# A decoder block's mixer: chunk inversion on four array quarters, weight splits awaited piece by piece, work moved at the head and in the last round

## The chip, the cores and the metric

The kernel runs on one core of a Trainium2 chip. The time is the device time of one launch in microseconds: the median of several runs, and for a profile the time of the one execution that was profiled.

## The reference

A decoder block for 256 tokens of width 1024, all in fp32. Two token mixers read the same normalised input: gated linear attention (4 heads) and RWKV-7 (16 heads of 64). Their outputs are gated, merged and projected; then each token goes to 4 of 32 experts.

```python
h = rms_norm(x, norm_mix_g)
z_gla, z_rwkv, z_gate = split(h @ w_in)             # 1024 -> 8448 columns
y_a, y_b = gla_branch(z_gla), rwkv7_branch(z_rwkv)  # causal recurrences over the tokens
g_a, g_b = split(sigmoid(z_gate))
x = x + (g_a * (y_a @ w_branch_a) + g_b * (y_b @ w_branch_b)) @ w_out
x = x + moe_ffn(rms_norm(x, norm_ffn_g))            # top 4 of 32 experts, each 1024 -> 2048 -> 1024
return rms_norm(x, norm_final_g)
```

The RWKV recurrence per head is S = S diag(w) + (S a) b^T + v k^T, y = S r. The kernel computes it by chunks of 64 tokens, for which a 64 x 64 triangular matrix is inverted per chunk and head.

## The kernel before, in words

**Stages.** The head normalises x and turns it into hT_hi and hT_lo, two parts of each value, with the features on the partitions. Then come the low-rank projections and the projections of round 0, four mixer rounds (`round_`, four heads of RWKV and a quarter of GLA each), the branch products (line 1975), the output projection (line 2012), routing, and the 32 experts (lines 2094 and 2139). The experts' weights, 2 MB and 1 MB a transfer, go into buffers that share their space with the mixer's, and SP issues them once yA and yB, the mixers' results, are complete.

**A projection** (`project`, line 1610) multiplies a weight block of 1024 x 256. Six blocks belong to a round: rk, rr, rv, qk, gv, og (`ROUND`). SP loads a block into one of three slots of `wring`; ACT writes its high part `w_hi` (`split_hi`, two buffers); POOL subtracts and writes `w_lo` in four instructions of two k each (`split_lo`, line 696), except for rk and rv of round 0, which DVE does in one (line 1361). TensorE then does three products per k: hi by hi, lo by hi, hi by lo (line 1634, or 1632 where the result has the tokens on the other side). Each block has two tiles j, each tile eight k. `await_lo` (line 474) makes the tile wait for the whole of `w_lo` ahead of its first product. The gates (ga, gb) are not split: they are multiplied in plain fp32 once `whole` says that hT has been put together (`join`, line 481: half by POOL, half by DVE).

**Order.** Projections of the next round stand between the steps of the present one as filler. `pieces` (line 81) lays the tiles of rounds 1 to 3 and of the gates, 416 pieces of one k, out over named points of the rounds; `STEPS` says how many pieces each point takes, and the last point of the last round takes what is left over. A round has the points in the order of `POINTS`: transposes ("tr"), the score matrices ("L", "LL", "X"), the inversion ("i2" to "i32"), then the state updates of four chunks ("pt", "s0", "u1" to "u3") and the outputs ("y"). Every engine has its own instruction list in program order, and they meet by semaphores. `fill_order` gives each product its PSUM bank in turn. In POOL's list a round is: gv and og of the next round, `inverses_start` (copies of the identity into T and G, which waits for the round's last use of them, PT), [the join, in round 2], rk, rr, rv of the round after, `gla_end`, qk, `rwkv_end` of this round, `bonus`.

**Inversion.** For the levels 2, 4, 8, 16 and 32 TensorE makes Z = N T, then T' = G Z and G' = Z G, for two halves `hh` of four heads' matrices, and the two 64-row halves h of the array work side by side, each from its own 64 partitions. `product` (line 1765) does one half of the heads, 8 matmuls of 64 x 64 x 64. ACT copies Z out of PSUM, DVE merges the blocks of T and G under masks with `copy_predicated` (line 1283).

```python
def product(name, hh, left, right):
    begin(name)
    for i in range(4 * hh, 4 * hh + 4):
        for h in range(2):
            last = pe.matmul(view(name, 4, CH)[tok[h], i - 4 * hh, :], mats[left][tok[h], i, :],
                             mats[right][tok[h], i, :], start=True, stop=True)
    end(last, name)
```

**The end of a round.** `y_sums` and `y_back` (line 1690) normalise the RWKV output; `rwkv_end` on POOL then makes yB. `y_back` of one round stands in the next round, between the steps "LK" and "L"; that of the last round stands alone, and the branch products wait behind it for yA and yB.

Of the kernel before, what the change touches and what calls it, by code (L numbers as in the profile page):

```python
# [57 lines left out]
POINTS = ("prep", "tr", "L", "LL", "X", "i2", "i4", "i8", "i16", "i32", "pt", "s0", "u1", "s1", "u2", "s2", "u3", "y")  # L58
STEPS = (
# [8 lines left out]
LAST_BANKS = (6, 1)  # L68

# [11 lines left out]
def pieces():  # L81
# [4 lines left out]
    for it in range(ITERS):  # L86
        for point, count in zip(POINTS, STEPS[it]):
            if (it, point) == (ITERS - 1, POINTS[-1]):
                count = len(tiles) * KD - at
# [13 lines left out]
def fill_order():  # L103
# [26 lines left out]
    for it in range(ITERS):  # L130
# [19 lines left out]
        for lev in LEVELS[1:]:  # L150
            order.extend(("Z", it, lev, hh) for hh in range(2))
            more(f"i{lev}")
            for hh in range(2):
                if lev != LEVELS[-1]:
                    order.append(("T", it, lev, hh))
                order.append(("G", it, lev, hh))
# [14 lines left out]
        order.extend([("U", it, 2, 0), ("U", it, 2, 1)])  # L171
        more("u2")
        order.append(("S", it, 2))
        z(("ns", it))
# [8 lines left out]
        z(("vs", it))  # L183
    z(("vb", ITERS - 1))
    for m in range(KD):
        z(("ba", m))
        z(("bb", m))
# [23 lines left out]
def bass_hybrid_gla_rwkv7_moe_block(  # L211
# [8 lines left out]
    with ExitStack() as ctx:  # L220
# [293 lines left out]
        def _(sp):  # L514
            sp.dma_start(xs[:, :, :], x[0].rearrange("(a p) d -> p a d", p=P)).then_inc(x_in, 16)
            rows = [
                (R_MIXG, 8, norm_mix_g[0]), (R_W0, 8, rwkv_w0[0]), (R_A0, 8, rwkv_a0[0]), (R_KK, 8, rwkv_k_k[0]),
                (R_KA, 8, rwkv_k_a[0]), (R_RK, 8, rwkv_r_k[0].rearrange("h n -> (h n)")), (R_LNW, 8, rwkv_ln_w[0]),
                (R_LNB, 8, rwkv_ln_b[0]), (R_MU, 26, rwkv_mu[0]), (R_GB, 4, gla_gate_bias[0]), (R_NG, 2, gla_norm_g[0]),
                (R_FFN, 8, norm_ffn_g[0]),  # L520
            ]
            for r0, n, src in rows:
                sp.dma_start(prow[r0:r0 + n, :], src.rearrange("(r c) -> r c", c=P)).then_inc(rows_in, 16)
# [104 lines left out]
        def _(pool):  # L628
# [109 lines left out]
        def _(act):  # L738
# [20 lines left out]

            act.wait_ge(x_in, 16)  # L760
# [6 lines left out]
            act.wait_ge(rstd_ready, 1)  # L767
            act.activation(xn[:, 0, :], xs[:, 0, :], ACT.Copy, scale=stat[:, 4:5]).then_inc(xn_ready, 1)
# [104 lines left out]
            def round_(it):  # L873
# [72 lines left out]
                y_root(it)  # L946

# [20 lines left out]
            y_rstd_back(ITERS - 1)  # L968

# [72 lines left out]
        def _(dve):  # L1042
# [27 lines left out]
            dve.tensor_scalar(xn[:, 1, :], xs[:, 1, :], stat[:, 5:6], None, ALU.mult).then_inc(xn_ready, 1)  # L1070
# [181 lines left out]
            def round_(it):  # L1252
# [5 lines left out]
                if it:  # L1258
                    y_rstds(it - 1)
                for kind, strict, incl in (("B", "N", "Mrb"), ("K", "Lak", "Mrk")):  # L1260
                    for hh in range(2):
# [3 lines left out]
                        link(dve.tensor_tensor(mats[strict][:, i4, :], view(name, 4, 2, CH)[:, :, 0, :], four(below[:, :]), ALU.mult))  # L1265
                        drains(dve.tensor_tensor(mats[incl][:, i4, :], view(name, 4, 2, CH)[:, :, 1, :], four(upto[:, :]),
                                                 ALU.mult), name)
                dve.wait_ge(eye_ready, 2 * (it + 1))
                for hh in range(2):
                    name = ("LL", it, hh)  # L1270
                    i4 = slice(4 * hh, 4 * hh + 4)
                    await_filled(dve, name)
                    link(dve.copy_predicated(mats["G"][:, i4, :], four(up8[:, 0, :]), mats["N"][:, i4, :]))
                    drains(dve.copy_predicated(mats["T"][:, i4, :], four(low8[:, 0, :]), view(name, 4, CH)), name)
                products, moved = gla_products(it), shift_steps(n) if n else iter(())
                for lev, nth in zip(LEVELS[1:], range(len(LEVELS))):
                    for hh in range(2):
# [22 lines left out]
                if n:  # L1300
                    key_rstds(n)
                gla_state(it, 0)
# [7 lines left out]
                if it + 2 == ITERS:  # L1310
                    join(dve, 1)
                if n:
                    normalise(n)
                update(it, 2)
                halves_of = second_half(n) if n else iter(())
# [5 lines left out]
                await_drained(dve, ("ns", it))  # L1321
# [918 lines left out]
```

## Time and profile before

| what | us |
| --- | --- |
| median of 3 runs | 1493.51 (1490.66 to 1494.28) |
| the profiled execution | 1492.24 |
| its span | 1489.9 |
| TensorE busy | 1338.8 (90%) |
| VectorE busy | 484.6 (33%) |
| ScalarE busy | 315.2 (21%) |
| GpSimd busy | 187.4 (13%) |
| first branch product | starts at 442.23 |
| first expert product | starts at 544.14 |

PE is TensorE, DVE VectorE, ACT ScalarE, POOL GpSimd, and SP issues the large transfers. Times in the profile count from the start of the span. In a row of the timeline the first number is the start, the second how long it lasted, and the brackets at the end hold the idle time ahead of it and what ended that. A multiplication of two fp32 operands leaves two records, so x16 stands for 8 such matmuls; those on fp32r parts leave one.

### The profile page before, as it was taken

The page shows a single profiled execution, that of the slowest core. Times are in us where ns is not written, and L with a number is a line of the kernel's source. Part 1 is how long each engine was busy: PE and PEld are TensorE (multiplying, and loading weights), DVE is VectorE, ACT ScalarE, POOL GpSimd, SP SyncE. Part 2 cuts the span into 40 slices and gives each one's busy share as a digit, 9 for nine tenths or more (in the row PEclk, how much of TensorE's full clock was granted, in tenths as well). Part 3 has the DMA queues.
Part 4 walks back from the last instruction along what each step waited for, and adds up shares of the span by engine and source line. Part 5 has one row for each costly group of instructions (what it writes and reads, how often), then busy time and mean ns, then how long its engine had stood idle before and what let it go on. Part 6 is the DMA issues. An engine that isn't in the chain of part 4 may idle for free.

```text
span 1489.9 us, 23264 instructions
## 1 busy us (share of the span) xinstructions
PE 1338.8 (90%) x9559; PEld 742.3 (50%) x9559; DVE 484.6 (33%) x987; ACT 315.2 (21%) x571; POOL 187.4 (13%) x169
## 2 busy tenths in 40 slices
PE   4989999989979999999899988988999899889986
PEld 4978788877868863333333323323333233323332
DVE  5646565654301132232222222221222122213222
ACT  4553546545120031011010001000100010001001
POOL 2663554712020000000000000000000000000000
PEclk8999999999989999999999999999999999999998
DMA  5431212211236979999999999999999999999993
GB/s 174 142 114 59 86 59 86 87 58 58 72 128 244 331 287 411 389 427 426 426 423 427 426 425 423 427 426 423 424 426 427 424 425 427 426 423 425 426 426 144
DMA packets 92277, 457.65 MB, mean 307 GB/s; under 512 B 7451, under 2 KB 57731, under 8 KB 59411
## 3 DMA queue, kind: packets, MB, share of 16 engines
q1 hardware_dynamic: 92179, 456.19, 76.0%
q8 instruction: 81, 1.33, 0.4%
q14 instruction: 17, 0.14, 0.0%
HBM read 455.12 MB, written 1.05 MB: 306 GB/s over the span
## 4 chain that ended last, share of the span: by engine, by line
PE 48%; DMA 39%; DVE 7%; issue 2%; ACT 2%; POOL 1%; SPq 0%; DVEq 0%; PEldq 0%
DMA w1s<-in_expert_w_dram 39%; PE pair L2094 15%; PE bank L1634 7%; PE bank L2139 4%; PE pair L1634 4%; PE bank L1975 2%; PE pair L1975 2%; PE pair L1770 1%; PE bank L1770 1%; PE bank L2012 1%; PE pair L2012 1%; PE bank L2057 1%; POOL w_lo L696 1%; DVE u L1103 1%; PE bank L2090 1%
## 5 line engine op out<-in xcount | busy, mean ns | idle before, releaser
L2094 PE MATMUL pair<-w1s,xg 128*64 128x512 f32 x2048 | 483.3, 607 | 72.1 <-DMA w1s<-in_expert_w_dram 62.1
L2094 PEld LDWEIGHTS pair<-w1s,xg 128*64 128x64 f32 x2048 | 141.1, 137 | 351.7 <-issue 252.5
L2139 PE MATMUL bank<-w2s,actT 128*64 128x512 f32 x1024 | 227.0, 595 | 0.0
L2139 PEld LDWEIGHTS bank<-w2s,actT 128*64 128x64 f32 x1024 | 70.7, 137 | 139.9 <-issue 139.9
L696 POOL TENSOR_TENSOR w_lo<-wring,w_hi 128x512 fp32r<-128x512 f32 (+1 forms) x96 | 126.2, 1348 | 90.3 <-ACT w_hi L758 90.3
L1492 DVE TENSOR_SCALAR ehot<-headones,same 128x128 fp32r<-128x128 f32 x33 | 9.4, 286 | 391.8 <-PE pair L2094 391.8
L1538 DVE TENSOR_TENSOR xs<-xs,pair 128x512 f32<-128x512 f32 x124 | 79.4, 681 | 114.5 <-PE pair L2181 114.5
L1005 ACT ACTIVATE work<-work 128x512 f32<-128x512 f32 x32 | 20.2, 632 | 452.0 <-DVE work L1513 452.0
L1503 DVE SCALAR_TENSOR_TENSOR eo_lo<-bank,slot_gate,eo_hi 128x512 fp32r<-128x512 f32 x32 | 24.0, 750 | 192.4 <-ACT eo_hi L1014 192.4
L1014 ACT ACTIVATE eo_hi<-bank,slot_gate 128x512 fp32r<-128x512 f32 x32 | 22.0, 688 | 288.3 <-PE bank L2139 288.3
L1634 PE MATMUL bank<-hT_hi,w_hi 128*128 128x256 f32 x184 | 59.2, 322 | 16.2 <-POOL w_lo L696 11.7
L1634 PE MATMUL bank<-hT_hi,w_lo 128*128 128x256 f32 x184 | 55.3, 301 | 0.0
L1634 PE MATMUL bank<-hT_lo,w_hi 128*128 128x256 f32 x184 | 54.9, 299 | 0.0
L2057 PE MATMUL bank<-sel,h_hi 128*128 128x256 f32 x140 | 39.3, 311 | 12.6 <-PE pair L2094 11.9
L2057 PEld LDWEIGHTS bank<-sel,h_hi 128*128 128x128 f32 x140 | 28.3, 202 | 41.1 <-issue 40.2
L1634 PEld LDWEIGHTS bank<-hT_hi,w_hi 128*128 128x128 f32 x184 | 38.5, 209 | 20.5 <-issue 14.7
L758 ACT ACTIVATE w_hi<-wring 128x2048 fp32r<-128x2048 f32 (+1 forms) x26 | 47.9, 1845 | 3.6 <-DMA wring<-in_w_in_dram 3.6
L1634 PE MATMUL pair<-hT_hi,w_hi 128*128 128x256 f32 (+1 forms) x160 | 46.7, 292 | 1.3 <-POOL w_lo L696 1.3
L1634 PE MATMUL pair<-hT_hi,w_lo 128*128 128x256 f32 (+1 forms) x160 | 45.2, 283 | 0.0
L1634 PE MATMUL pair<-hT_lo,w_hi 128*128 128x256 f32 (+1 forms) x160 | 44.7, 279 | 0.0
L1634 PEld LDWEIGHTS bank<-hT_lo,w_hi 128*128 128x128 f32 x184 | 38.7, 210 | 0.5 <-issue 0.5
L1634 PEld LDWEIGHTS bank<-hT_hi,w_lo 128*128 128x128 f32 x184 | 38.3, 208 | 0.0
(443 smaller groups left out, 1830.3 us busy)
## 6 DMA issues: line engine op xcount, KB each, us to landing
w1s<-in_expert_w_dram SPq DMA_DIRECT2D x128, 2048.0 KB, 24.4
w2s<-in_expert_w_dram SPq DMA_DIRECT2D x124, 1024.0 KB, 23.1
wring<-in_w_in_dram SPq DMA_DIRECT2D x29, 1024.0 KB, 5.3
wring<-in_w_in_dram SPq DMA_DIRECT2D x8, 512.0 KB, 4.7
wring<-in_w_branch_a_dram SPq DMA_DIRECT2D x4, 1024.0 KB, 6.4
wring<-in_w_branch_b_dram SPq DMA_DIRECT2D x4, 1024.0 KB, 5.3
wring<-in_w_out_dram SPq DMA_DIRECT2D x4, 1024.0 KB, 7.8
w2s<-in_expert_w_dram SPq DMA_DIRECT2D x2, 2048.0 KB, 21.1
```

The costliest lines, as they stand in the source:

```text
L696: pool.tensor_tensor(lo[:, k:k + 2, :], slot[:, k:k + 2, :], hi[:, k:k + 2, :].bitcast(F32), ALU.subtract).then_inc(w_lo_ready, 1)
L758: act.activation(hi, slot, ACT.Copy).then_inc(w_hi_ready, 1)
L1014: act.activation(eo_hi[:, :], banks[5][:, :], ACT.Copy, scale=slot_gate[:, 0:1]).then_inc(eo_hi_ready, 1)
L1503: dve.scalar_tensor_tensor(out=eo_lo[:, :], in0=banks[5][:, :], scalar=slot_gate[:, 0:1], in1=eo_hi[:, :].bitcast(F32), op0=ALU.mult, op1= ...
L1538: return dve.tensor_tensor(acc[:, n, 512 * h:512 * h + 512], acc[:, n, 512 * h:512 * h + 512], banks[bank + h][:, :], ALU.add)
L1634: last = pe.matmul(o, w[:, k, cols], h[:, k, :], start=first, stop=end_)
L1770: last = pe.matmul(view(name, 4, CH)[tok[h], i - 4 * hh, :], mats[left][tok[h], i, :], mats[right][tok[h], i, :], start=True, stop=True)
L1975: last = pe.matmul(view(name, T), w[:, k, P * (m % 2):P * (m % 2) + P], src[:, k, :], start=(k == 0), stop=(k == KD - 1))
L2012: last = pe.matmul(view(name, T), gates[:, k, P * tt:P * tt + P], w[:, k, :], start=(k == 0), stop=(k == KD - 1))
L2057: last = pe.matmul(o[:, k, :], h[:, tt, f0:2 * P * part + 2 * P:2], sel[:, tt, :, :].rearrange("p e s -> p (e s)"), start=(tt == 0 and h i ...
L2094: last = pe.matmul(banks[1 + j // 2][64 * (j % 2):64 * (j % 2) + 64, :], x[:, k, :], w1s[:, k, 512 * j:512 * j + 512], start=False, stop=( ...
L2139: last = pe.matmul(banks[5][64 * dh:64 * dh + 64, :], actT[:, 2 * q + b, 64 * half:64 * half + 64], w2[:, f, 512 * dh:512 * dh + 512], sta ...
```

## The change

The diff has these parts, cut to their core:

- *Points and loads.* Two new points, "vs" (behind the sums of y) and "vb" (behind the last `y_back`); "prep" takes 57 pieces instead of 48; in round 3 6 and 16 pieces stand at "vs" and "vb". The sum stays 416. Other tiles thereby fall on other points: rk2 begins at "pt" of round 0 (before at "s0"), qk2 at "u3" of round 0 (before at "tr" of round 1), gv2 at "LL" of round 1 (before at "i4"), gv3 at "X" of round 2 (before at "i4").
- *Waits by piece.* A tile waits for `w_hi` ahead of its first product, and for each pair of k of `w_lo` only ahead of the product that reads it. DVE's two splits come in four pieces too.
- *Head.* The twelve small row transfers go from SP's queue to ACT's, behind a table load for Sqrt; DVE scales both halves of xn; TensorE does 10, 6 and 4 matmuls on the identity in three places.
- *Inversion.* N for the second half of the heads is computed with its rows in the other half of the partitions (the new product "LN", 8 matmuls); Z and T of both halves of the heads are done in one loop over all four quarters. Each level then waits for both halves.
- *Orders.* The join of round 2 comes earlier on POOL and DVE; `gla_sums` and its followers one point earlier; DVE's GLA products one per level instead of two; branch a no longer waits for yB.

```diff
-POINTS = ("prep", "tr", "L", "LL", "X", "i2", "i4", "i8", "i16", "i32", "pt", "s0", "u1", "s1", "u2", "s2", "u3", "y")
+POINTS = ("prep", "tr", "L", "LL", "X", "i2", "i4", "i8", "i16", "i32", "pt", "s0", "u1", "s1", "u2", "s2", "u3", "y", "vs", "vb")
 STEPS = (
-    (48, 4, 4, 4, 2, 5, 5, 5, 5, 5, 6, 8, 8, 8, 8, 6, 6, 4),
-    (0, 4, 4, 4, 2, 5, 5, 5, 5, 5, 6, 8, 8, 8, 8, 6, 6, 4),
-    (0, 4, 4, 4, 2, 5, 5, 5, 5, 5, 6, 9, 0, 0, 8, 6, 6, 4),
-    (0, 4, 4, 4, 2, 4, 4, 4, 4, 4, 6, 6, 6, 6, 6, 6, 6, 4),
+    (57, 4, 4, 4, 2, 5, 5, 5, 5, 5, 6, 8, 8, 8, 8, 6, 6, 4, 0, 0),
+    (0, 4, 4, 4, 2, 5, 5, 5, 5, 5, 6, 8, 8, 8, 8, 6, 6, 4, 0, 0),
+    (0, 4, 4, 4, 2, 5, 5, 5, 5, 5, 6, 0, 6, 8, 8, 6, 6, 4, 0, 0),
+    (0, 3, 3, 3, 2, 4, 4, 4, 4, 4, 4, 4, 4, 5, 5, 4, 5, 6, 6, 16),
 )
 VECTOR_SPLITS = (("rk", 0), ("rv", 0))
 
 
 LAST_BANKS = (6, 1)
+WARM = (10, 6, 4)
...
+        order.append(("LN", it))
...
-        def await_lo(eng, n):
+        def await_lo(eng, n, k):
 
             if blocks[n] in VECTOR_SPLITS:
-                eng.wait_ge(w_lo_by_vector, VECTOR_SPLITS.index(blocks[n]) + 1)
+                eng.wait_ge(w_lo_by_vector, KD // 2 * VECTOR_SPLITS.index(blocks[n]) + k // 2 + 1)
             else:
-                eng.wait_ge(w_lo_ready, KD // 2 * sum(b not in VECTOR_SPLITS for b in blocks[:n + 1]))
+                eng.wait_ge(w_lo_ready, KD // 2 * sum(b not in VECTOR_SPLITS for b in blocks[:n]) + k // 2 + 1)
...
+                if it + 2 == ITERS:
+                    join(pool, 0)
                 split_lo("rk", it + 2)
                 split_lo("rr", it + 2)
-                if it + 2 == ITERS:
-                    join(pool, 0)
                 split_lo("rv", it + 2)
...
+            act.preload_act_table(ACT.Sqrt)
+            for r0, n, src in rows:
+                act.dma_start(prow[r0:r0 + n, :], src.rearrange("(r c) -> r c", c=P)).then_inc(rows_in, 16)
...
-            act.wait_ge(rstd_ready, 1)
-            act.activation(xn[:, 0, :], xs[:, 0, :], ACT.Copy, scale=stat[:, 4:5]).then_inc(xn_ready, 1)
...
+                gla_root(it)
                 more("u2")
                 if n:
                     softplus(n)
-                gla_root(it)
...
-            dve.tensor_scalar(xn[:, 1, :], xs[:, 1, :], stat[:, 5:6], None, ALU.mult).then_inc(xn_ready, 1)
+            for tt in range(NT):
+                dve.tensor_scalar(xn[:, tt, :], xs[:, tt, :], stat[:, 4 + tt:5 + tt], None, ALU.mult).then_inc(xn_ready, 1)
...
+                name = ("LN", it)
+                await_filled(dve, name)
+                drains(dve.tensor_tensor(mats["N"][:, 4:8, :], view(name, 4, CH), four(below[:, :]), ALU.mult), name)
...
-                        for k, mask in (("T", low8), ("G", up8)):
-                            if k == "T" and lev == LEVELS[-1]:
-                                continue
+                    for k, mask in (("T", low8), ("G", up8)):
+                        for hh in range(2 if k == "G" or lev != LEVELS[-1] else 0):
...
-                        for _ in itertools.islice(products, 2):
+                        for _ in itertools.islice(products, 1):
...
+                if it + 2 == ITERS:
+                    join(dve, 1)
...
-                dve.tensor_tensor(lo, slot, hi.bitcast(F32), ALU.subtract).then_inc(w_lo_by_vector, 1)
+                for k in range(0, KD, 2):
+                    dve.tensor_tensor(lo[:, k:k + 2, :], slot[:, k:k + 2, :], hi[:, k:k + 2, :].bitcast(F32),
+                                      ALU.subtract).then_inc(w_lo_by_vector, 1)
...
+            def keep_warm(n):
+
+                for _ in range(n):
+                    pe.matmul(banks[3][:, 0:P], ident[:, :], ident[:, :], start=True, stop=True)
+
+            pe.wait_ge(ident_ready, 1)
+            keep_warm(WARM[0])
             pe.wait_ge(rows_in, 12 * 16)
-            pe.wait_ge(ident_ready, 1)
             begin(("par",))
             end(pe.transpose(view(("par",), NROWS), prow[0:NROWS, :], ident[0:NROWS, 0:NROWS]), ("par",))
+            keep_warm(WARM[1])
...
                     if n < split_blocks:
-                        await_lo(pe, n)
+                        pe.wait_ge(w_hi_ready, n + 1)
...
+                        if m == 2 and j == 0 and k % 2 == 0:
+                            await_lo(pe, n, k)
...
+                name = ("LN", it)
+                begin(name)
+                for jt in range(4):
+                    for h in range(2):
+                        last = pe.matmul(view(name, 4, CH)[tok[1 - h], jt, :], ch4["b"][feat[1], jt, tok[h]],
+                                         AR[feat[1], jt, 0, tok[h]], start=True, stop=True)
+                end(last, name)
...
+                def products(names, of, left, right, source, result):
+
+                    for name in names:
+                        begin(name)
+                    for i in range(4):
+                        for hh, h in of:
+                            last = pe.matmul(view(names[hh], 4, CH)[tok[result[hh][h]], i, :], mats[left][tok[source[hh][h]], 4 * hh + i, :],
+                                             mats[right][tok[source[hh][h]], 4 * hh + i, :], start=True, stop=True)
+                            if i == 3 and (hh, h) in (of[1], of[3]):
+                                end(last, names[hh])
...
+                straight, crossed = ((0, 1), (0, 1)), ((0, 1), (1, 0))
                 before_lev = None
                 for lev in LEVELS[1:]:
+                    await_drained(pe, ("LN", it))
                     for hh in range(2):
                         await_drained(pe, ("LL", it, hh) if before_lev is None else ("T", it, before_lev, hh))
-                        product(("Z", it, lev, hh), hh, "N", "T")
+                    products([("Z", it, lev, hh) for hh in range(2)], ((0, 0), (0, 1), (1, 1), (1, 0)), "N", "T", crossed, straight)
                     more(f"i{lev}")
                     for hh in range(2):
                         await_drained(pe, ("Z", it, lev, hh))
                         if before_lev is not None:
                             await_drained(pe, ("G", it, before_lev, hh))
-                        if lev != LEVELS[-1]:
-                            product(("T", it, lev, hh), hh, "G", "Z")
+                    if lev != LEVELS[-1]:
+                        products([("T", it, lev, hh) for hh in range(2)], ((0, 0), (0, 1), (1, 0), (1, 1)), "G", "Z", straight, crossed)
+                    for hh in range(2):
                         product(("G", it, lev, hh), hh, "Z", "G")
                     before_lev = lev
...
+                gla_sums(it)
                 more("u2")
                 state(2)
-                gla_sums(it)
...
-            pe.wait_ge(yA_ready, ITERS)
-            pe.wait_ge(yB_ready, ITERS)
+            for tile, first, stop in PIECES[ITERS - 1, "vb"]:
+                project(*tile, first, stop)
             for m in range(KD):
-                for key, kind, src in (("ba", "wa", yA), ("bb", "wb", yB)):
+                for key, kind, src, done in (("ba", "wa", yA, yA_ready), ("bb", "wb", yB, yB_ready)):
+                    if m == 0:
+                        pe.wait_ge(done, ITERS)
```

## Rows read from the trace of the kernel before

**Rows 1.** Windows: us, busy time of PE, PEld, DVE, ACT, POOL, PEclk, DMA share, GB/s.

```profile
690.00:1490.00 800.00, 707.22 (x3225) 252.09 (x3225) 193.90 (x415) 82.01 (x169) 0.00 (x0) 0.99 0.98 412
```

**Rows 2.** Waits of PE, 0 to 442.2 us: total us, times, longest us.

```profile
PE bank L1634 <- POOL w_lo L696: 11.7, 3, 4.5
...
PE bank L1634 <- DVE w_lo L1361: 4.6, 1, 4.6
...
PE bank L1770 <- DVE mT L1283: 2.6, 3, 2.3
PE pair L1819 <- DVE Ss L1216: 2.6, 1, 2.6
PE pair L1948 <- DVE roots L1322: 2.5, 2, 1.5
PE bank L1632 <- POOL w_lo L696: 2.2, 1, 2.2
...
PE pair L1674 <- DVE roots L1332: 1.6, 1, 1.6
PE pair L1770 <- DVE mT L1283: 1.5, 4, 1.0
...
PE bank L1634 <- issue: 0.8, 1, 0.8
PE bank L1835 <- DVE Xs L1237: 0.6, 1, 0.6
```

**Rows 3.** Pieces of the chain that ended last: start us, us, what.

```profile
0.72 5.08 DMA xs<-in_x_dram
...
32.06 2.21 DVE w_lo L1361
...
89.88 8.69 PE bank L1634 x48
98.57 5.68 PE pair L1634 x48
...
436.13 6.10 issue
442.23 9.81 PE bank L1975 x32
452.04 6.91 PE pair L1975 x32
```

**Rows 4.** Timeline of PE, from 18.2 us: the first product of the projections.

```profile
18.32 0.55 PE L1634 MATMUL bank<-hT_hi,w_hi 128*128 128x256 f32 x1 [3.78 <-POOL w_lo L696]
```

**Rows 5.** Timeline of SP's queue and of ACT in the head.

```profile
5.33 1.02 SPq L564 DMA_DIRECT2D wring<-in_w_in_dram  x2
...
8.03 1.28 ACT L766 ACT_TABLE_LOAD   x1
```

**Rows 6.** Timeline of PE: round 0's products, line 1889, round 2's y_back.

```profile
120.52 0.63 PE L1770 MATMUL pair<-mT,mN 64*64 64x64 f32 x16
...
121.55 0.39 PE L1632 MATMUL pair<-w_hi,hT_hi 128*128 128x256 f32 x1
...
184.77 0.65 PE L1889 MATMUL bank<-mMrb,Xs 64*64 64x64 f32 x32
...
274.37 1.09 PE L1674 MATMUL pair<-ident,roots 128*64 128x128 f32 x16
```

**Rows 7.** Timeline of DVE: line 1104 in rounds 1 and 2.

```profile
208.91 1.65 DVE L1104 TENSOR_TENSOR uv<-zs 128x512 f32<-128x512 f32 x1
...
289.24 0.69 DVE L1104 TENSOR_TENSOR uv<-zs 128x512 f32<-128x512 f32 x1
```

**Rows 8.** Timeline of POOL: inverses_start, gla_end, the split of gv3.

```profile
144.30 0.61 POOL L655 COPY mT<-eye 128x512 f32<-128x512 f32 x1 [18.52 <-PE pair L1804]
...
181.26 2.52 POOL L665 TENSOR_SCALAR yA<-og,pcol 128x256 f32<-128x256 f32 x2
...
282.95 4.99 POOL L696 TENSOR_TENSOR w_lo<-wring,w_hi 128x512 fp32r<-128x512 f32 x4
```

More of the change, by code:

```diff
@@ L87, in pieces @@
         for point, count in zip(POINTS, STEPS[it]):
-            if (it, point) == (ITERS - 1, POINTS[-1]):
-                count = len(tiles) * KD - at
             plan[it, point] = []
@@ L152, in fill_order @@
             more(f"i{lev}")
-            for hh in range(2):
-                if lev != LEVELS[-1]:
-                    order.append(("T", it, lev, hh))
-                order.append(("G", it, lev, hh))
+            if lev != LEVELS[-1]:
+                order.extend(("T", it, lev, hh) for hh in range(2))
+            order.extend(("G", it, lev, hh) for hh in range(2))
         order.extend([("Q", it), ("PT", it, 0), ("PT", it, 1)])
@@ L171, in fill_order @@
         order.extend([("U", it, 2, 0), ("U", it, 2, 1)])
+        z(("ns", it))
         more("u2")
         order.append(("S", it, 2))
-        z(("ns", it))
         more("s2")
@@ L183, in fill_order @@
         z(("vs", it))
+        more("vs")
     z(("vb", ITERS - 1))
+    more("vb")
     for m in range(KD):
@@ L515, in _ @@
             sp.dma_start(xs[:, :, :], x[0].rearrange("(a p) d -> p a d", p=P)).then_inc(x_in, 16)
[L516 to L523, printed above, removed]
             w1v = expert_w1[0].rearrange("e (n p two) c -> e p n (two c)", p=P, two=2)
@@ L758, in split_hi @@
                 act.activation(hi, slot, ACT.Copy).then_inc(w_hi_ready, 1)
+            rows = [
+                (R_MIXG, 8, norm_mix_g[0]), (R_W0, 8, rwkv_w0[0]), (R_A0, 8, rwkv_a0[0]), (R_KK, 8, rwkv_k_k[0]),
+                (R_KA, 8, rwkv_k_a[0]), (R_RK, 8, rwkv_r_k[0].rearrange("h n -> (h n)")), (R_LNW, 8, rwkv_ln_w[0]),
+                (R_LNB, 8, rwkv_ln_b[0]), (R_MU, 26, rwkv_mu[0]), (R_GB, 4, gla_gate_bias[0]), (R_NG, 2, gla_norm_g[0]),
+                (R_FFN, 8, norm_ffn_g[0]),
+            ]
+            act.preload_act_table(ACT.Sqrt)
+            for r0, n, src in rows:
+                act.dma_start(prow[r0:r0 + n, :], src.rearrange("(r c) -> r c", c=P)).then_inc(rows_in, 16)
             act.wait_ge(x_in, 16)
@@ L946, in round_ @@
                 y_root(it)
+                more("vs")
             for j in range(2):
@@ L968, in _ @@
             y_rstd_back(ITERS - 1)
+            for tile, _, stop in PIECES[ITERS - 1, "vb"]:
+                if stop == KD:
+                    take(*tile)
             def split_biases():
@@ L1259, in round_ @@
                     y_rstds(it - 1)
+                dve.wait_ge(eye_ready, 2 * (it + 1))
                 for kind, strict, incl in (("B", "N", "Mrb"), ("K", "Lak", "Mrk")):
@@ L1309, in round_ @@
                 state(it, 1)
-                if it + 2 == ITERS:
-                    join(dve, 1)
                 if n:
@@ L1314, in round_ @@
                 update(it, 2)
+                await_drained(dve, ("ns", it))
+                dve.reciprocal(roots[:, 16:18], roots[:, 16:18]).then_inc(gla_rstd, 1)
                 halves_of = second_half(n) if n else iter(())
@@ L1320, in round_ @@
                     pass
-                await_drained(dve, ("ns", it))
-                dve.reciprocal(roots[:, 16:18], roots[:, 16:18]).then_inc(gla_rstd, 1)
                 update(it, 3)
@@ L1601, in _ @@
                 end(last, name)
+            keep_warm(WARM[2])
             for c in range(KD // 2):
@@ L1745, in round_ @@
                     for hh, h in quarters:
-                        last = pe.matmul(view(names[hh], 4, CH)[tok[h], jt, :], AR[feat[hh], jt, 0, tok[h]],
+                        last = pe.matmul(view(names[hh], 4, CH)[tok[h if hh == 0 else 1 - h], jt, :], AR[feat[hh], jt, 0, tok[h]],
                                          ch4["b"][feat[hh], jt, tok[h]], start=True, stop=True)
@@ L1763, in round_ @@
                 more("X")
+                def products(names, of, left, right, source, result):
[7 more added lines that the diff above has]
+                                end(last, names[hh])
                 def product(name, hh, left, right):
                     begin(name)
-                    for i in range(4 * hh, 4 * hh + 4):
+                    for i in range(4):
                         for h in range(2):
-                            last = pe.matmul(view(name, 4, CH)[tok[h], i - 4 * hh, :], mats[left][tok[h], i, :],
-                                             mats[right][tok[h], i, :], start=True, stop=True)
+                            last = pe.matmul(view(name, 4, CH)[tok[h], i, :], mats[left][tok[h], 4 * hh + i, :],
+                                             mats[right][tok[h], 4 * hh + i, :], start=True, stop=True)
                     end(last, name)
+                straight, crossed = ((0, 1), (0, 1)), ((0, 1), (1, 0))
                 before_lev = None
                 for lev in LEVELS[1:]:
+                    await_drained(pe, ("LN", it))
                     for hh in range(2):
                         await_drained(pe, ("LL", it, hh) if before_lev is None else ("T", it, before_lev, hh))
-                        product(("Z", it, lev, hh), hh, "N", "T")
+                    products([("Z", it, lev, hh) for hh in range(2)], ((0, 0), (0, 1), (1, 1), (1, 0)), "N", "T", crossed, straight)
                     more(f"i{lev}")
@@ L1783, in round_ @@
                             await_drained(pe, ("G", it, before_lev, hh))
-                        if lev != LEVELS[-1]:
-                            product(("T", it, lev, hh), hh, "G", "Z")
+                    if lev != LEVELS[-1]:
+                        products([("T", it, lev, hh) for hh in range(2)], ((0, 0), (0, 1), (1, 0), (1, 1)), "G", "Z", straight, crossed)
+                    for hh in range(2):
                         product(("G", it, lev, hh), hh, "Z", "G")
@@ L1894, in round_ @@
                 y_sums(it)
+                more("vs")
             def gla_scores(it):
```

13 lines of the change are left out of this document (7 added, 6 removed).

## The prediction

> **What bounds the kernel now.** The windows view comes first. From 690 us on the DMA engines are busy 0.98 of the time and move 412 GB/s, while TensorE has idle time to spare [rows 1]: the experts run at the speed of their weights. Those weights go into buffers that the mixer uses until yA and yB are complete, so the stream can't start earlier by itself; what the mixer saves before its branch products, the whole rest moves forward. The mixer, up to 442 us, is TensorE's: TensorE's waits there [rows 2] are short and few, and the rest of the time it multiplies. So there are three things to win before 442 us: these waits, the stretches at the lower clock behind them, and multiplications that take less time. The chain shows the second: 48 matmuls take 8.69 us right behind a wait and 5.68 us later [rows 3], so a stretch at 1.2 GHz of some 6 us costs 3 us at most. I price each us of it at 0.44: the stretch behind the longest waits of POOL's w_lo (some 6 us, 2.5 to 2.75 as not all of it is busy) and a short one (3.4 us, 1.5). Where a stall of the new kernel leaves one, I count 1 to 2 us.
>
> **The change, part by part.** Every sum is against the profiled execution, 1492.24 us (its span is 1489.9), which lies 1.27 us under the median of 1493.51.
>
> *Head.* The first product waits 3.78 us for w_lo [rows 4]. The first weights leave SP's queue at 5.33 us, behind twelve small row transfers of some 0.34 us each; ACT loads a table for 1.28 us inside the chain to the normalised rows [rows 5]. Moving the twelve to ACT's queue brings the weights forward by 4.1 us, and the early table load takes 1.28 us off the chain. The chain then ends at hT_lo, some 2.1 us earlier. The twelve issues and the table load now stand before ACT's squares: 12 x 0.34 + 1.28 = 5.4 us, beside a wait for x that lasts until 5.80 us [rows 3], so nothing; 0 to +3 if ACT issues more slowly. xn's first half moves from ACT to DVE (some 0.75 us) and is hidden by the same gain. The first rk split becomes four pieces on DVE, and TensorE starts its third product on the first: of the 4.6 us wait [rows 2] three quarters of the 2.21 us split [rows 3] go, -1.66. The 20 idle matmuls for warmth lie in waits: at best they give back the low stretch (-2.7), at worst they overrun (+2); I take nothing. Sum **-3.75**.
>
> *Between the head and round 0.* The 4.5 us wait [rows 2] and the low stretch behind it (2.75) go, since TensorE follows POOL piece by piece. POOL needs some 1.28 us per piece of two k (four in 4.99 to 6 us, [rows 8]), TensorE 0.71 (48 matmuls in 5.68, [rows 3]); over four pieces that gives back 2.3, with 0.3 for the start 2.6, and I leave 1 us of low clock. The nine further pieces in "prep" come out of later points and cost nothing in themselves. **-3.7**; between -7.3 (no pacing) and 0 (POOL as late as today).
>
> *Inversion.* Two Z products stand one behind the other today: a pair takes 1.03 us [rows 6]. Line 1889 does 16 such matmuls on four quarters in 0.65 us with the tail of the last [rows 6]; I take 0.63 for a pair of Z, -0.40, and a little less, -0.38, for a pair of T. Five Z pairs and four T pairs per round make -3.5. The eight LN products cost 0.5, the wait for their bank behind a longer DVE block 0.7, and the wait for both T copies in place of one about 0.2 in each of three levels: -1.7 per round, **-6.8** in four. Not seen before is that wait for both copies: bounds are 0 and 1 us per level (two copies of 0.45 us), +0 to +12 over all levels; the pieces between levels give the copies time, so near the low end. The 4.1 us of waits on mT [rows 2] go: in round 0 DVE's copies stand behind u and uv, 1.65 us each while POOL splits, 0.69 us where it doesn't [rows 7], and POOL is through sooner relative to TensorE. Against it, the gv blocks of rounds 1 and 2 are consumed as POOL makes them: three further pieces each at 1.28 against 0.71, +1.7, and in round 2 one uv that now meets POOL, +0.96. Together, -6.8 - 4.1 + 1.7 x 2 + 0.96, **-6.5**.
>
> *Round 0.* The third wait for POOL, at "s2" (11.7 in all less 3.78 and 4.5, so 3.4; [rows 2, 4]) and 2.5 us of low clock go, since rk2 and rr2 come nine pieces earlier. But "pt" now wants rk2, whose w_lo POOL makes only behind inverses_start, which waits for PT (144.30, [rows 8]): two copies of 0.61 to 0.68, 1.28 for the first piece and twice 0.57 of pacing, less 0.1 for the products that go ahead, **+3.6**. At "u3" qk2 is wanted, which stands in POOL's queue behind gla_end (one product of a split's length, then 2.52 of yA from 181.26, [rows 8]): first piece some 3.5 us late, and 1 us of low clock. Sum **+2.2**.
>
> *Round 1.* The 2.2 us wait of L1632 [rows 2] and its 1.5 of low clock go, and 1.0 of roots. But gv2 is now wanted at "LL" instead of "i4". POOL reaches it only after rwkv_end and bonus, and these wait for the y_back that stands between LN and L. Round 2 has the same path in the clear: y_back starts at 274.37 [rows 6], gv's split at 282.95 [rows 8], so with 1.28 the first piece is there 9.9 us behind y_back. TensorE is there after y_back itself (1.09, [rows 6]), four pieces of L and two of LL at 0.36 (5.68 / 16) and LL's 16 products (like line 1889's, 0.65), 3.9 us: 9.9 - 3.9, less 0.1 for the two products that go ahead, **+5.9**, and 2 of low clock. "pt" is late by 1.9 and "y" by 0.75, as in round 0, with fewer pieces. Sum **+5.8**; between 0 and +9.
>
> *Round 2.* The join moves from behind "s0" into idle time of POOL and DVE: the waits behind it (2.6 for Ss, 0.6 for Xs, 0.8 of issue; [rows 2]) and 2.2 of low clock go, as do 1.5 of roots (L1948, [rows 2]), since the sums for GLA now come a point earlier. POOL's half stands ahead of splits that don't exist in this round; ACT's root ahead of softplus and DVE's reciprocal ahead of its shifts delay these by under 1 us each, and the pieces of "u2" and "s2" cover that (their cost uncovered: +1). At "X" gv3 is late as gv2 was, but three pieces and X's own products further on, some 5.8 us behind y_back: +4.1 and 1.5 of low clock. Sum **-2.1**.
>
> *Tail.* All 28 last gate pieces stand before the sums of y today. 6 of them move behind the sums and 16 behind y_back, and cover the 1.6 us for the roots [rows 2] and the 6.10 us [rows 3] in which POOL ends yB; 16 pieces take 6.9 us. The first 32 branch matmuls take 9.81 instead of 6.91 [rows 3], which also goes. Branch a no longer waits for yB. Behind the wait for yB now stand only products that it feeds. **-10.2**; between -7 and -10.5.
>
> Sum: -3.75 - 3.7 - 6.5 + 2.2 + 5.8 - 2.1 - 10.2 = **-18.2**; on the median 1493.51 - 18.2 = 1475.3, forecast **1475**. A difference under 0.3% (4.5 us) can't be told from none here.
>
> **One rule against the inversion.** In the trace two row halves write one bank at the same time already: 16 matmuls in two products take 1.03 us, 0.064 each [rows 6], while a 256-column matmul takes 0.43 (two records each, 32 in 6.91 us, [rows 3]), so 64 columns alone would be 0.108 by a quarter of it. The Trainium skill, "TensorEngine Tiling (Array Packing)", Gotcha 1: PSUM Pressure, says that different row tiles cannot access the same PSUM bank simultaneously; by that rule Z and T, where both halves' rows write one bank, gain nothing. That is rival B.
>
> **Rivals.** *A, the stalls don't come.* While TensorE waits at pt, u3, LL and X, DVE's copies catch up, and later waits vanish in return. I counted some 30 us of stalls and their low clock; if half to two thirds are hidden, 15 to 20 us more are gone: about 1457. For it: DVE has idle time in every round. Against: the queue of POOL is in order, and TensorE's too. *B, the quarters don't overlap* and the nine pairs stay as they are: 4 x 3.5 = 14.1 back, 1489.4, no difference that can be told. Against it are rows 6. *C, the end doesn't move*, since the stream of weights sets it from its own start: 1493.5. For it are the 0.98 of [rows 1]; against it, that the buffers come free with the mixer. *D, slower:* each of the five new stalls (prep, pt, u3, LL, X) leaves the clock at 1.2 GHz. I have 5.5 us for that in the sum; the most that a row shows is 9.81 - 6.91 = 2.9 us after the 6.10 us wait [rows 3], at 0.44 some 6.6 us of low clock. At 14 us after each it is 5 x 14 x 0.44 = 31, +25 on my sum: 1500. It decides from some 13 us per stall on: 5 x 13 x 0.44 = 28.6, which leaves +4.9.
>
> **How the numbers follow.** Forecast 0.66 (its own range 1466 to 1484), A 0.14, B 0.06, C 0.06, D 0.08. Faster 0.80, same (B, C) 0.12, slower 0.08. The range reaches down to A's 1456 and up to B's 1490; outside are D, C and a rest of A, some 0.18.
>
> **What would show it.** Right: no wait of 6 us ahead of line 1975's first matmul, and both its first groups near 6.9; pairs of Z products in 0.6 us; waits on POOL's w_lo at pt and u3 of round 0, LL of round 1 and X of round 2, 3.5 to 6 us each. Wrong: those stalls under 1.5 us (A), Z pairs still 1 us (B), the branch earlier but the last expert not (C), granted clock at half for over 10 us behind stalls (D).

## The result and the profile after

The changed kernel takes 1486.43 us (median of 10 runs, 1482.8 to 1488.96), the kernel before 1492.12 on the same chip. The ratio is 0.9956, with an interval of 0.9946 to 0.9965: by it 6.6 us faster (5.7 by the medians), where 18 were forecast. The profiled span is 1484.2 us, 5.7 less than before.

Where did the other 12 us stay? The first starts of steps that both kernels have tell it. In the table, "moved" is the time of the filler pieces that stand ahead of that step now and behind it before (9 at 0.36 us, later five gate pieces at 0.43 too); without it, the difference is what the stage itself won or lost, and the last column is the forecast for the same stretch.

| first start of | before | after | difference | moved | without it | stretch | forecast |
| --- | --- | --- | --- | --- | --- | --- | --- |
| `key_back` (head) | 77.50 | 78.96 | +1.5 | 0 | +1.5 | +1.5 | -3.75 |
| round 0, "tr" | 104.10 | 103.68 | -0.4 | 3.2 | -3.6 | -5.1 | -3.7 |
| round 0, PT | 143.41 | 139.84 | -3.6 | 3.2 | -6.8 | -3.2 | -4.0 |
| round 1, "tr" | 187.69 | 191.50 | +3.8 | 3.2 | +0.6 | +7.4 | +2.2 |
| round 2, "tr" | 268.71 | 278.53 | +9.8 | 3.2 | +6.6 | +6.0 | +5.6 |
| round 3, "tr" | 351.27 | 360.75 | +9.5 | 5.4 | +4.1 | -2.5 | -2.7 |
| output projection | 501.43 | 495.17 | -6.3 | 0 | -6.3 | -10.4 | -11.9 |

Two stretches miss by 5 us each, the head and what follows PT in round 0; the others are within 1.5. The waits of TensorE after, up to 440 us (total, times, longest), answer to [rows 2]:

```profile
PE bank L1655 <- DVE w_lo L1371: 6.6, 2, 6.4
PE bank L1655 <- POOL w_lo L689: 6.1, 4, 4.1
PE bank L1653 <- POOL w_lo L689: 5.5, 1, 5.5
PE pair L1655 <- POOL w_lo L689: 4.0, 4, 2.2
PE bank L1799 <- DVE mT L1292: 4.0, 8, 1.4
PE bank L1695 <- DVE roots L1157: 3.6, 1, 3.6
...
PE pair L1653 <- POOL w_lo L689: 3.2, 1, 3.2
PE pair L1799 <- DVE mT L1292: 3.0, 8, 0.7
...
PE bank L1655 <- DVE hT_lo L1084: 2.5, 1, 2.5
PE pair L1763 <- DVE mMrb L1275: 1.3, 2, 0.7
PE bank L1763 <- DVE mMrb L1275: 1.3, 2, 0.7
```

The joins' waits and those of the tail are gone, the waits for w_lo are larger than before (25.4 us in all, 19.8 before), those for mT grew from 4.1 to 7.0 us, and LN's bank is a new one.

**The head** on TensorE's timeline of after; the first product answers to [rows 4]:

```profile
10.54 0.31 PE L1609 MATMUL bank<-ident,prow 104*128 104x104 f32 x1 [2.54 <-DMA prow<-in_norm_ffn_g_dram]
10.68 1.98 PE L1603 MATMUL bank<-ident 128*128 128x128 f32 x12
12.45 1.06 PE L1618 MATMUL bank<-ident,yA 128*128 128x128 f32 x4
...
19.00 0.36 PE L1655 MATMUL bank<-hT_hi,w_hi 128*128 128x256 f32 x1 [2.49 <-DVE hT_lo L1084]
```

The rows are there at 10.5 us (7.98 before), the six warming matmuls take 1.8 us behind them although xn is ready at 10.0, and the first product starts 0.7 us later than before, not 2.1 earlier. The weights, issued 4.1 us earlier (at 1.24 instead of 5.33 us), let ACT begin their split at 10.15; in experiment 10, with the rows on SP's queue again, ACT waits for them until 11.08. So they come 0.9 us earlier, not 4.1. The next lines are POOL's and DVE's timelines, a little later:

```profile
32.23 6.57 POOL L689 TENSOR_TENSOR w_lo<-wring,w_hi 128x512 fp32r<-128x512 f32 x4 [14.29 <-ACT w_hi L751]
...
32.57 6.79 DVE L1371 TENSOR_TENSOR w_lo<-wring,w_hi 128x512 fp32r<-128x512 f32 x4
```

POOL now splits rr at the same time as DVE splits rk, and both are slow: DVE's 2.21 us [rows 3] became 6.79, POOL's split took 6.57 against 4.95 at 183.69 in the same trace. `key_back` then waits 3.55 us for DVE's roots (1.69 before): in both kernels DVE's chain sets this step.

**Round 0 behind PT, round 1 at "LL" and round 2 at "X"**, TensorE's timeline with the stalls at "pt", "u3", "LL" and "X", then two of the low stretches from the windows (the second begins 2.4 us before its stall ends; columns as in [rows 1]; the last number but two is the granted clock):

```profile
140.74 0.28 PE L1655 MATMUL pair<-hT_lo,w_hi 128*128 128x256 f32 x1
143.25 0.39 PE L1655 MATMUL pair<-hT_hi,w_lo 128*128 128x256 f32 x1 [2.23 <-POOL w_lo L689]
...
185.00 0.38 PE L1655 MATMUL bank<-hT_hi,w_lo 128*128 128x256 f32 x1 [4.06 <-POOL w_lo L689]
...
208.50 0.58 PE L1653 MATMUL bank<-w_lo,hT_hi 128*128 128x256 f32 x1 [5.51 <-POOL w_lo L689]
...
296.88 0.39 PE L1653 MATMUL pair<-w_lo,hT_hi 128*128 128x256 f32 x1 [3.23 <-POOL w_lo L689]
```

```profile
144.70:155.00 10.30, 10.30 (x53) 8.15 (x52) 1.34 (x4) 2.45 (x5) 7.10 (x6) 0.50 0.01 2
...
206.10:213.00 6.90, 4.50 (x42) 4.07 (x42) 0.00 (x0) 0.60 (x1) 6.90 (x6) 0.51 0.19 65
```

The stalls stand where they were forecast and have about the size: 2.2 at "pt", 4.06 at "u3", 5.5 at "LL", 3.2 at "X". But behind the one of 2.2 us, and one of 0.27 that follows it, the clock is 1.2 GHz for 10.3 us, with TensorE busy all the time. How long such a stretch lasts differs between executions. In the trace of experiment 7, where a stall of 2.23 us stands at the same place, the granted clock is 0.50 for 3.3 us only (143.9 to 147.2). Behind the stalls of 1.17 and 0.27 us at "pt" of round 1 it is low for some 7 us in that trace (232.8 to 239.5), and 1.00 in the trace of the changed kernel (236 to 252).

**The tail**, TensorE's timeline and the first branch group in the chain, against the 6.10 and 9.81 us of [rows 3]:

```profile
426.18 0.95 PE L1686 MATMUL bank<-headones,ysd 128*128 128x2 f32 x8
426.99 2.84 PE L1655 MATMUL pair<-hT,wring 128*128 128x256 f32 x12
429.75 1.09 PE L1695 MATMUL bank<-ident,roots 128*64 128x128 f32 x16
430.78 7.17 PE L1655 MATMUL pair<-hT,wring 128*128 128x256 f32 x32
437.79 0.38 PE L2020 MATMUL bank<-yA,wring 128*128 128x256 f32 x1
```

```profile
437.95 6.91 PE bank L2020 x32
```

No row carries a wait, and the branch runs at full clock from its start. The end moves with it: the output projection starts 6.3 us earlier and the span is 5.7 us shorter, so rival C is out.

### The profile page after: what moved, and what is told of

Its sections match the earlier page's. It is cut to its first block, busy times and chain, and to the rows that moved or that the text cites. A ratio compares the mean times of both kernels' runs of the same rounds, so it can differ in the third digit from the quotient of the medians.

```text
span 1484.2 us, 23501 instructions
## 1 busy us (share of the span) xinstructions
PE 1332.3 (90%) x9663; PEld 733.5 (49%) x9663; DVE 475.7 (32%) x994; ACT 318.8 (21%) x575; POOL 185.0 (12%) x169
## 4 chain that ended last, share of the span: by engine, by line
PE 44%; DMA 42%; DVE 6%; POOL 3%; issue 2%; ACT 2%; ACTq 0%; SPq 0%; PEldq 0%; DVEq 0%; POOLq 0%
DMA w1s<-in_expert_w_dram 41%; PE pair L2139 14%; PE bank L1655 5%; PE pair L1655 4%; PE bank L2184 4%; PE bank L2020 2%; PE pair L2020 2%; POOL w_lo L689 1%; DVE mT L1292 1%; PE bank L2057 1%; PE pair L2057 1%; PE bank L2102 1%; PE pair L1653 1%; PE pair L1799 1%; PE bank L1799 1%
## 5 line engine op out<-in xcount | busy, mean ns | idle before, releaser
L1655 PE MATMUL bank<-hT_hi,w_lo 128*128 128x256 f32 x176 | 51.4, 292 | 12.8 <-DVE w_lo L1371 6.6
L1655 PE MATMUL bank<-hT_hi,w_hi 128*128 128x256 f32 x176 | 52.5, 298 | 2.5 <-DVE hT_lo L1084 2.5
L1655 PE MATMUL pair<-hT_hi,w_lo 128*128 128x256 f32 (+1 forms) x168 | 48.6, 289 | 4.0 <-POOL w_lo L689 4.0
L1655 PE MATMUL pair<-hT_hi,w_hi 128*128 128x256 f32 (+1 forms) x168 | 50.6, 301 | 0.0
L1655 PE MATMUL bank<-hT_lo,w_hi 128*128 128x256 f32 x176 | 49.8, 283 | 0.0
L1655 PEld LDWEIGHTS bank<-hT_hi,w_lo 128*128 128x128 f32 x176 | 33.9, 192 | 14.6 <-DVE w_lo L1371 7.6
L2102 PE MATMUL bank<-sel,h_lo 128*128 128x256 f32 x140 | 36.2, 290 | 0.5 <-DVE h_lo L1436 0.5
L1015 ACT ACTIVATE actT<-bank 128x512 f32<-128x512 f32 x32 | 19.1, 597 | 79.7 <-PE bank L2166 79.7
```

The source lines that it names most:

```text
L1655: last = pe.matmul(o, w[:, k, cols], h[:, k, :], start=first, stop=end_)
L2102: last = pe.matmul(o[:, k, :], h[:, tt, f0:2 * P * part + 2 * P:2], sel[:, tt, :, :].rearrange("p e s -> p (e s)"), start=(tt == 0 and h i ...
```

## The experiments

Times "against before" come from the ratio of each run to the kernel before on its chip, times 1492. Four kernels hold one part each, a fifth is the changed kernel without what is left; then POOL's list is reordered, and at last the head is undone on top of that. Each diff is cut to the lines that name the change.

**1. The inversion alone.** LN, the loop over four quarters and DVE's order, put into the kernel before:

```diff
-                        product(("Z", it, lev, hh), hh, "N", "T")
+                    products([("Z", it, lev, hh) for hh in range(2)], ((0, 0), (0, 1), (1, 1), (1, 0)), "N", "T", crossed, straight)
```

> The kernel before with the inversion on four quarters alone (LN, Z and T in one loop, DVE's order of copies), everything else as before. Theory of the prediction: -1.7 us per round and the waits on mT gone, -6.8 to -10.9 in all. Theory from the trace of after: pairs of Z take 0.6 us, but the waits for LN's bank (0.67 per round) and for mT (7.0 us in sum there) give most of it back: -2 to -5. Rival (two row halves can't write one bank at once): pairs stay at 1.0 us, +1 to +5.

Measured: 0.9983 (0.997 to 0.9997), -2.5 us. The lines of the changed kernel's timeline show the same pattern, a pair of T, a pair of G, a pair of Z, and LN:

```profile
119.09 0.69 PE L1799 MATMUL bank<-mZ,mG 64*64 64x64 f32 x32
119.61 1.10 PE L1809 MATMUL pair<-mG,mZ 64*64 64x64 f32 x32
121.03 0.69 PE L1799 MATMUL bank<-mT,mN 64*64 64x64 f32 x32 [0.32 <-DVE mT L1292]
...
197.90 0.68 PE L1763 MATMUL pair<-AR,chb 64*64 64x64 f32 x16 [0.67 <-DVE mMrb L1275]
```

From the first start to the next the pair takes 0.52 us, not 1.03 [rows 6]: the quarters do overlap, better than the 0.63 of the sum. LN costs 1.3 (0.67 of wait, 0.61 of work). What fails is the rest: in this run TensorE still waits 8.3 us for mT, against 4.1 before, 0.32 in nearly each level and 2.6 and 1.7 us where u and uv stand ahead of the copies. At the 2.6 us, in round 0, POOL splits beside DVE (119.76 to 125.64) and uv takes 1.64 us; in the changed kernel, whose loads leave POOL idle there, uv takes 0.69 and the wait is 0.34.

**2. The head alone**, with whole-block waits as before.

```diff
+            act.preload_act_table(ACT.Sqrt)
+            for r0, n, src in rows:
+                act.dma_start(prow[r0:r0 + n, :], src.rearrange("(r c) -> r c", c=P)).then_inc(rows_in, 16)
```

> The kernel before with the new head alone (row transfers on ACT's queue, table load first, xn on DVE, the warming matmuls; splits and waits as before). Prediction: -2.1 at the first product and in the end. Theory from the trace of after: the rows land some 2.5 us later than before, the six warming matmuls behind them add 1.8, so the first product stands 0.5 to 1 us later and the end moves by 0 to +2.

Measured: 1.0024 (1.0012 to 1.0035), +3.6 us. Here the rows land at 11.46 and the first product starts at 20.44, 2.1 us later than before. The sign is the second theory's; even that was too kind.

**3. The tail alone.**

```diff
-    (0, 4, 4, 4, 2, 4, 4, 4, 4, 4, 6, 6, 6, 6, 6, 6, 6, 4),
+    (0, 4, 4, 4, 2, 4, 4, 4, 4, 4, 6, 6, 6, 6, 6, 6, 6, 6, 6, 16),
```

> The kernel before with only the last round's gate pieces spread (6 ahead of the sums of y, 6 behind them, 16 behind the last y_back) and branch a no longer waiting for yB. Prediction and the theory from the trace agree on -9 to -10.4 (the waits of 1.57 and 6.10 us and the low clock of 2.9 go); rival: the branch weights or the experts' stream take the place, -3 or less.

Measured: 0.993 (0.9907 to 0.9953), -10.4 us, as both said.

**4. The waits by piece alone** (with DVE's splits in four).

```diff
-                        await_lo(pe, n)
+                        pe.wait_ge(w_hi_ready, n + 1)
```

> The kernel before with only the waits by piece (and DVE's two splits in four pieces); loads, orders, inversion and head as before. Theory: the three waits for a whole block (4.5, 3.4, 2.2 us) shrink to the wait for a first piece and pacing, with less low clock: -5 to -9; at rk of round 0 nothing, as DVE's pieces take 1.7 us each beside POOL's. Rival: the wait only moves on, as POOL's last piece sets the end of the block anyway: -2 or less.

Measured: 0.9937 (0.9918 to 0.9957), -9.4 us. None of the waits for POOL's w_lo is longer than 0.53 us in this trace, and that at rk in round 0 shrinks too, from 4.6 to 2.7, as POOL begins rr only at 35.5 us there, behind DVE's split (2.49 us).

The four parts are worth -2.5 + 3.6 - 10.4 - 9.4 = -18.7 together. The change as a whole has -6.6. So the part that is left, the new loads with the joins and GLA sums, should cost 12 us.

**5. That part undone.** The changed kernel with the loads, the joins and the GLA sums of before; of the loads only the new end of round 3 stays.

```diff
-    (57, 4, 4, 4, 2, 5, 5, 5, 5, 5, 6, 8, 8, 8, 8, 6, 6, 4, 0, 0),
+    (48, 4, 4, 4, 2, 5, 5, 5, 5, 5, 6, 8, 8, 8, 8, 6, 6, 4, 0, 0),
```

> The changed kernel with the loads of rounds 0 to 2 and the joins and GLA sums of before; the head, the waits by piece, the inversion and the tail are the new ones. Theory: the parts add up (measured alone: head +3.6, waits -9.1, inversion -2.5, tail -10.4, in all -18.4) and the new loads cost 10 us or more, so 1474 to 1478. Rival: the parts hide each other and the loads cost little, 1482 or more.

Measured: 1474.88 us, 0.9868 (0.9846 to 0.9889), -19.7 us: the parts add up to within 1 us, and this last one costs 13 us as it stands.

**6. POOL's order.** With the new loads the high parts are ready long before POOL gets to the low ones (rk2 at 125.6 and 141.9 us, qk2 175.6 and 183.7, gv2 182.9 and 207.2). So POOL's list is reordered, and nothing else:

```diff
-                split_lo("gv", it + 1)
+                if it == 0:
+                    split_lo("gv", 1)
                 split_lo("og", it + 1)
+                split_lo("rk", it + 2)
                 if it + 1 < ITERS:
                     inverses_start(it + 1)
...
-                split_lo("rk", it + 2)
                 split_lo("rr", it + 2)
                 split_lo("rv", it + 2)
-                gla_end(it)
                 split_lo("qk", it + 2)
+                gla_end(it)
+                split_lo("gv", it + 2)
                 rwkv_end(it)
```

> The changed kernel with POOL's list reordered: rk of the round after ahead of inverses_start, qk ahead of gla_end, gv ahead of rwkv_end; nothing else differs. Theory: the stalls at pt (2.2), u3 (4.1), LL (5.5), X (3.2) and two of 1.2 and their low clock come from the order of POOL's queue alone, as the high parts were ready 6 to 24 us earlier: -14 to -25 us against the changed kernel, so 1461 to 1472. Rival A (stalls only take time that TensorE would have waited for something else): -5 or less, 1481 or more.

Measured: 1463.3 us, 0.9792 (0.9772 to 0.9812), -31 against before and -24 against the changed kernel, as the theory said. In its waits no row for POOL's w_lo is left; the longest are DVE's:

```profile
PE bank L1657 <- DVE w_lo L1373: 7.5, 1, 7.5
PE bank L1801 <- DVE mT L1294: 6.7, 8, 2.8
PE pair L1801 <- DVE mT L1294: 5.9, 8, 2.4
```

The waits on mT grew from 7.0 to 12.6 us, so a part of the stalls did come back as other waits, but 24 us were gained: rival A is out, here and in the prediction, whose stalls did come. With POOL's new order the new loads are 11 us better than the old loads with the old order (experiment 5); the old loads with the new order were not run.

**7. gv ahead of `rwkv_end` alone**, of that diff only what moves gv.

> The changed kernel with gv of the round after ahead of rwkv_end in POOL's list, nothing else moved. Theory: the stalls at LL of round 1 (5.5 us) and X of round 2 (3.2 us) and their low clock (6.8 and 3.4 us) go: -10 to -13, 1473 to 1476. Rival (TensorE then waits for mT instead, since DVE's copies used the stall to catch up): -5 or less.

Measured: 1474.95 us, 0.9881 (0.9853 to 0.9908), 11 us under the changed kernel, as its theory said: nearly half of it is in this one step.

**8. rk ahead of `inverses_start` alone.**

> The changed kernel with one step of POOL's list moved: rk of the round after ahead of inverses_start. Theory: the stall at pt of round 0 (2.2 us) is the cause of the 10.2 us of low clock behind it, so both go, and the 1.2 us at pt of round 1: -5 to -8 against the changed kernel, 1478 to 1481. The prediction's pricing (the stall without low clock): -2 to -3.5, 1483 to 1484.

Measured: 1484.14 us, 0.9942 (0.9922 to 0.9962), 2 us under the changed kernel. By the total the theory falls (the prediction's pricing is nearer), by the trace it holds locally, for these two executions: from PT to the second `key_back` this run takes 10.95 us (145.46 to 156.41), the changed kernel 18.75. But the inversion ahead of it takes 4.0 us more (from "tr" to PT 40.1 instead of 36.2). POOL now splits rk2 there, and DVE's shift steps run beside it. POOL, DVE and TensorE's wait in this run, three views:

```profile
127.31 5.53 POOL L689 TENSOR_TENSOR w_lo<-wring,w_hi 128x512 fp32r<-128x512 f32 x4 [5.99 <-ACT w_hi L751]
```

```profile
128.03 3.68 DVE L1114 SCALAR_TENSOR_TENSOR u<-u,pcol,zs 128x256 f32<-128x256 f32 x3
131.75 1.37 DVE L1251 TENSOR_TENSOR chk<-gq,dsh 128x256 f32<-128x256 f32 x1
133.15 0.44 DVE L1292 COPY_PREDICATED mT<-low,bank 128x256 f32<-128x256 uint8 x1
```

```profile
PE bank L1799 <- DVE mT L1292: 6.4, 8, 2.8
```

The same three steps and the chk product in the changed kernel, where POOL is idle:

```profile
126.36 1.53 DVE L1114 SCALAR_TENSOR_TENSOR u<-u,pcol,zs 128x256 f32<-128x256 f32 x3
127.92 0.43 DVE L1251 TENSOR_TENSOR chk<-gq,dsh 128x256 f32<-128x256 f32 x1
```

Some 7.8 us of stall and low clock went. 4.0 came back, 2.5 of them as a longer wait on mT (2.83 instead of 0.32) and the rest as low clock behind that wait (0.50 from 135.6 to 139); the head of this run was 1.4 us later besides.

**9 to 11. The head, on top of POOL's order:** the head of before; the rows on SP's queue with the rest new; no warming, whose diff this is.

```diff
-WARM = (10, 6, 4)
+WARM = (0, 0, 0)
```

> The reordered kernel of the last call (1463.3) with the head of before (rows on SP, xn's half on ACT, no warming). Theory from the traces: the new head costs 1.5 to 3.6 us, so 1459.5 to 1462, with the first product at 18.3 us and the transposes of xn starting at 11.1. Rival, the prediction's: the new head saves 2.1 us at the first product, so 1465 or more.

> The reordered kernel with the twelve row transfers back on SP's queue ahead of the weights; table load first, xn on DVE and the warming matmuls stay. Theory: the rows land 2.5 us late because the 1 MB weight blocks were sent ahead of them; so here they land at 8.0 again, the six warming matmuls end ahead of xn, and the first product stands 1.5 to 2.5 us earlier than 19.0. Rival: the rows are late because ACT issues them; that gives the same here, but then the weights, 4 us later here, would hold the first product at 18.3. The end: 1460.5 to 1463.

> The reordered kernel without the 20 warming matmuls. Theory: the transposes start 1.8 us earlier (10.7), the first product at some 17.3; but the granted clock falls to half over the first projections as before, which gives back 1.5 to 2.7 us: 1462 to 1466. Rival: the warming is needless, the clock stays up: 1461 or less.

Measured: 1460.01, 1460.82 and 1457.6 us, against 1463.3 with the new head. Without warming the transposes start at 10.73 and the first product at 17.94; with the rows on SP the rows land at 8.03 and the first product starts at 18.43; with the old head at 18.45. In all three POOL starts rr at 34.2 to 34.9 instead of 32.3, behind DVE's split of rk, which takes 2.49 us again (5.71 in experiment 6). Experiments 9 and 10 came out as expected in time; the first product of experiment 10 came 0.6 us before 19.0, and not 1.5 to 2.5, as the weights were later there. Leaving out the warming gained most, against its theory: the granted clock did fall (0.50 from 17.5 to 23.5), but TensorE's wait for the split shrank from 7.5 to 2.8 us, and `key_back` comes 6.3 us earlier than in experiment 6. Whether the rows are late for ACT's queue or for the weights ahead of them was not told apart.

**12. DVE's shift steps spread**, two per level in place of three, on top of 11.

> The reordered kernel without warming (1457.6) with two of DVE's shift steps per level of the inversion instead of three, the rest behind the levels. Theory: the waits on mT of 2.8, 1.5, 2.4 and 1.6 us come from u and uv ahead of T's copies in DVE's list; with fewer per level they shrink by a third to a half: -2 to -4, 1454 to 1456. Rival: the wait moves with u and uv, which stay in the same levels: within 1 us of 1457.6.

Measured: 1455.73 us (1453.91 to 1457.72), 0.9748 (0.9729 to 0.9766). The waits on mT fell from 12.9 to 9.5 us in its trace, the longest from 2.8 to 1.9; the gain of 1.9 is inside the spread of the runs. This is the fastest version here, some 37 us under the kernel before.

## Why the prediction was right or wrong

The sign held, the size did not: 6.6 instead of 18.2. The time lies inside the wide range (down to A's 1456, up to B's 1490) and 2 us outside the forecast's own (1466 to 1484). It lies near B's 1489.4, but not by B's path: the pairs of products do take half the time.

- **Head, wrong** (-3.75 forecast, +1.5 in the changed kernel; without the split of rk -2.1 forecast, +3.6 alone). Three steps failed. "Moving the twelve to ACT's queue brings the weights forward by 4.1 us" took the issue for the arrival, which came 0.9 us earlier. The "so nothing; 0 to +3" for the rows, together with "lie in waits: ... I take nothing" for the warming, put at nothing what came near both upper bounds, one behind the other: rows 2.5 us late, then 1.8 us of warming on the path. The -1.66 for the rk split held where DVE split alone (4.6 to 2.7 us in experiment 4) and failed in the whole change, where POOL's rr stood beside it (6.4 us of wait).
- **Round 0, wrong** (+2.2, measured +7.4). The stalls are of the size that was forecast (2.2 and 4.06 against 3.6 and 3.5), but at "pt" no low clock was counted. 10.3 us at 1.2 GHz, at 0.44 each 4.5 us, are nearly all of the miss. That is rival D at one of its five places; at "u3", "LL" and "X" the low stretches were 3.4 to 6.9 us, about as priced. By the 3.3 us of experiment 7 it would have been 1.5 us, so some 3 of the 4.5 belong to this execution (an estimate from one trace each).
- **Inversion, right in the multiplications, wrong in the waits** (-6.8 and -4.1 for the waits on mT; alone -2.5, between -0.4 and -4.5). A pair takes 0.52 us, and rival B is out. The Trainium skill's rule in "TensorEngine Tiling (Array Packing)", Gotcha 1, which B stood on, doesn't show here as lost time: eight matmuls of two row halves into one bank, and eight into a second, run in 0.52 us, half of what two products took one behind the other. The step that failed is "the 4.1 us of waits on mT go": they became 7.0 in the changed kernel, 0.32 in nearly every level, and 8.3 alone.
- **Rounds 1 and 2, right in time:** +6.0 against +5.6 and -2.5 against -2.7, with the stalls at "LL" and "X" where POOL's queue had put them. In part this is luck: these stalls were 0.4 and 0.9 us shorter than forecast, and 1.3 and 2.4 us of waits on mT that should have gone stayed.
- **Prep and tail, right:** -5.1 against -3.7; the tail alone gave -10.4 against -10.2.
- **The whole:** the 12 us can be placed in two ways. By the stretches of the table they lie in the head and behind PT of round 0. By the parts measured alone they lie in the head (5.7 us) and the inversion (8.4). What is left of the sum, the waits by piece with loads and joins, stands in it with -1.66 - 3.7 + 2.2 + 5.8 - 2.1 + 1.7 x 2 + 0.96 = +4.9, and came to -9.4 + 13 = +3.6. The two ways differ because the parts act on each other, as experiment 1 shows for uv beside POOL; how much of the second 5 us is this and how much the clock of one execution stays open.

## What to carry to other kernels

When filler work is moved earlier, look up in each helper's queue what stands ahead of its operands; here one line's place in POOL's list was worth 11 us. A part that makes data ready earlier also changes which engines work at the same time, so price a moved step by the durations of the engine that it will run beside. Measure parts alone before the sum: two parts of this change were worth 20 us, and two cost 17.

## What was not expected of the hardware

- A stall of 2.2 us was followed by 10.3 us at 1.2 GHz although TensorE was busy in all of them, and by 3.3 us in another run's trace; one of 4.06 us by 3.4 us. The length of the stall did not set the length of the low stretch.
- DVE slows by more than two times beside POOL's split: its three shift steps take 1.53 us alone and 3.68 beside it, the split of rk 2.49 and 6.79. POOL's split slows less, from 4.95 to 6.57 us.
- The twelve small transfers landed 2.5 us later (10.5 instead of 7.98 us) although their issue was through at 5.5 us (5.3 before). In the same head the weights were issued 4.1 us earlier and were there 0.9 us earlier.
